# An attention and MLP layer whose first v tile is multiplied unsplit in plain float32

## The chip, the core and the metric

One core of a Trainium2 chip runs the whole kernel. The metric is the device time of one execution in microseconds (us); lower is better. The engines named below are TensorE (PE; its weight loads are PEld), VectorE (DVE), ScalarE (ACT), GpSimd (POOL) and SyncE (SP), which issues most transfers.

## What is computed

One layer on x (256 tokens by 1024), float32 throughout: an RMS norm with a gain row, causal attention over 16 heads with a relative-position bias, the residual, a second norm, a squared-ReLU MLP of width 4096, the residual, and a last norm. With 256 tokens there is one block of 256 keys, so the block-sparse attention of the reference comes down to the tokens' own causal block.

```python
def rmsnorm(x, g):
    y = x * lax.rsqrt(jnp.mean(x * x, axis=-1, keepdims=True) + NORM_EPS)
    return y * g
...
q, k, v = jnp.split(rmsnorm(h, norm_mix) @ w_in, 3, axis=-1)
...
h = h + (softmax(q @ k.T * dh ** -0.5 + bias, causal) @ v) @ w_out
h = h + square(relu(rmsnorm(h, norm_mlp) @ w_up)) @ w_down
return rmsnorm(h, final_norm)
```

## The kernel before

**Tokens and tiles.** The 256 tokens are two blocks of 128 (`TB`, index `tb`), the 1024 features eight blocks of 128 (`KB`, index `k`). Every weight matrix is read in tiles of 1 MB (1024 x 256 for the input projection) into one of four slots of `raw`. The input projection has 12 such tiles in the order of `IN_PARTS`: v, q, k of the first four heads (tiles 0, 1, 2), then q, k, v of the next four, and so on (tile `t` goes to slot `t % 4`).

**Split products.** A float32 weight tile isn't multiplied as it is. ScalarE casts each half tile to `w_hi` (type fp32r, L494; L577 for the very first half), VectorE forms `w_lo = raw - w_hi` (L672), and the activations are split likewise into high and low parts of `yT` (ScalarE L522, VectorE L724). A product is then three fp32r products: high by high, high by low, low by high. For v (L280, L281, L282) these are 24 products of 256 columns for each token block; for q and k (L297, L298) the high and low parts of y stand side by side in one product of 512 columns.

**The start.** SyncE issues, in this order, the gain row (4 KB, L187), x's first token block (512 KB, L188), the identity (64 KB, L189), half of v tile 0 (L190), x's second block (L191), the other half of tile 0 (L192), and then tiles 1, 2, 3 and on (L183), each later one waiting until the split of the tile that held its slot is done (`lo_done`). GpSimd's queue brings the three small tables of the bias. TensorE spreads the gain row over 128 partitions with two products of one row (K = 1, 512 columns, L416). VectorE and ScalarE each sum half of the squares of x's first block (L820, L508), ScalarE takes the root (L516), VectorE the reciprocal (L713) and `y = x * rstd * gain` in two halves (L718). TensorE transposes y in eight pieces (L250), ScalarE and VectorE split the result, and `v_unit` multiplies. In the midst of the first v unit TensorE transposes the second token block.

**What follows.** After the two v units TensorE forms the product of the bias tables (L423), then two q units and two k units of tiles 1 and 2 (`qk_unit`). Each unit accumulates in bank 0 or 1 (`UNIT`) and waits until the contents of that bank have been taken away (`unit_free`): for the first q unit, until ScalarE has copied v to `v_sb` (`v_copy`, L527). ScalarE switches its table from Sqrt to Exp (L581) after the splits of y and before the casts of tile 1. From there on the orders of all engines are written out by hand, one list of steps for each engine, tied by counting semaphores. The softmax of the first four heads (L742, L540, L758) begins within the second group's q units; the MLP is a loop over chunks of 256 hidden units (L342 is its main product).

```python
# scalar, before
nc.scalar.preload_act_table(ACT.Sqrt)
for tb in range(TB):
    norm_square(0, tb, 0, (x_loaded[tb], 16), ss_late)
    norm_root(0, tb, 0)
...
    yT_hi(0, tb)
nc.scalar.preload_act_table(ACT.Exp)
for half in range(2):
    hi_tile(1, half)
hi_tile(2, 0)
v_copy(0, 0)
```

Of the kernel before, what the change touches and what calls it, by code (L numbers as in the profile page):

```python
# [48 lines left out]
MLP0 = OUT0 + CHUNKS_OUT  # L49
IN_PARTS = [(0, "v"), (0, "q"), (0, "k")] + [(c, part) for c in range(1, CHUNKS_IN) for part in "qkv"]  # L50
# [26 lines left out]
def build(nc, x, rel_bias, norm_mix, norm_mlp, mlp_up, mlp_down, w_in, w_out, final_norm,  # L77
# [9 lines left out]
    with ExitStack() as ctx:  # L87
# [21 lines left out]
        oT = sb("oT", [P, PAIRS, 2, T], F32R)  # L109
        part = sb("part", [P, 2, T])  # L110
# [24 lines left out]
        BIAS = 2  # L135
# [10 lines left out]
        raw_first, gain_spread, ones_made = sem("raw_first"), sem("gain_spread"), sem("ones_made")  # L146
# [30 lines left out]
        def _(sp):  # L177
# [9 lines left out]
            nc.sync.dma_start(gain[0:1, :], norm_mix).then_inc(gain_first, 16)  # L187
            nc.sync.dma_start(h_sb[:, 0, :], x_rows[0]).then_inc(x_loaded[0], 16)  # L188
            nc.sync.dma_start(ident[:], identity).then_inc(ident_loaded, 16)  # L189
            nc.sync.dma_start(cols(raw, 0)[:, 0:4, :], w_in_v[:, 0:4, 2 * D:2 * D + CW]).then_inc(raw_first, 16)  # L190
            nc.sync.dma_start(h_sb[:, 1, :], x_rows[1]).then_inc(x_loaded[1], 16)  # L191
            nc.sync.dma_start(cols(raw, 0)[:, 4:8, :], w_in_v[:, 4:8, 2 * D:2 * D + CW]).then_inc(raw_full[0], 16)  # L192
            for t, (c, part) in enumerate(IN_PARTS):
                if t:
                    own = slice(PART_BASE[part] + c * CW, PART_BASE[part] + (c + 1) * CW)
                    load(t % SLOTS, w_in_v[:, :, own], 2 * (t - SLOTS) + 2 if t >= SLOTS else None)
            for q in range(CHUNKS_OUT):
                load(q, w_out_v[:, 2 * q:2 * q + 2, :], 2 * (OUT0 + q - SLOTS) + 2)
            with sp.Fori(0, CHUNKS_UP // 2) as i:
                for r in range(2):  # L200
                    load(2 * r, up_v[:, :, bass.ds(i * 2 * CW + r * CW, CW)], 8 * i + 26 + 4 * r)
                    load(2 * r + 1, down_v[:, bass.ds(i * 4 + 2 * r, 2), :], 8 * i + 28 + 4 * r)
# [10 lines left out]
        def _(pool):  # L213
            nc.gpsimd.dma_start(rel_sb[:], rel_bias).then_inc(tables_loaded, 16)
            nc.gpsimd.dma_start(onehot_sb[:], bucket_onehot).then_inc(tables_loaded, 16)
            nc.gpsimd.dma_start(fill_sb[:], causal_fill).then_inc(tables_loaded, 16)
# [23 lines left out]
        def _(pe):  # L240
# [23 lines left out]
            def v_unit(c, tb, first=False):  # L264
# [3 lines left out]
                if not first:  # L268
                    pe.wait_ge(lo_done, n + 2)
                    unit_free(n + tb)  # L270
# [3 lines left out]
                for k in range(KB):  # L274
                    if first and k % 4 == 0:
                        pe.wait_ge(ylo_done, 2 * tb + k // 4 + 1)
                        if k and tb == 0:
                            transposes(0, 1)
                        pe.wait_ge(lo_done, k // 4 + 1)
# [665 lines left out]
```

## Time and profile before

| | |
|---|---|
| median of 3 runs | 316.43 us (315.7 to 316.58) |
| profiled execution, first to last instruction (its span; its own time is known by this alone) | 314.9 us |
| TensorE busy | 301.6 us, 96% of the span |
| VectorE busy | 208.9 us, 66% |
| ScalarE busy | 160.7 us, 51% |
| GpSimd busy | 6.5 us, 2% |
| moved by DMA | 55.94 MB, 178 GB/s on the mean |

Times in the profile count from the start of the span. A row of the timeline gives the start, the duration, the engine, the line and operation with its output and inputs, how many instructions were merged, and in brackets the idle time ahead of it with what ended it. Matmuls overlap, so the distance of their starts tells more than their durations. A float32 product appears as two matmul records, an fp32r product and a transpose as one. "SPq" is the queue of SyncE; the time to landing runs from a transfer's issue to its completion.

### The profile page before, as it was taken

Reading aid. Unit: us, or ns where it says so; the run is one execution under the profiler, and the core shown is the slowest. Engines: PE = TensorE matmul, PEld = TensorE weight load, DVE = VectorE, ACT = ScalarE, POOL = GpSimd, SP = SyncE. Lnnn points to the kernel's source line nnn. Section 1 sums busy time; section 2 is a strip of 40 time slices with the busy share of each in tenths; the row PEclk is TensorE's granted clock in tenths of the full one; section 3 lists DMA queues with packets and bytes.
Section 4 is the critical chain, followed back from the end, with each engine's and each line's share of the span. In section 5 each row is a group of like instructions: output and inputs, shape, how many; then the busy total and the mean of one; then the engine's idle time right before and its main releaser. Section 6 shows DMA issues by size and latency. Waiting matters only on the chain.

```text
span 314.9 us, 4661 instructions
## 1 busy us (share of the span) xinstructions
PE 301.6 (96%) x1686; PEld 255.2 (81%) x1686; DVE 208.9 (66%) x398; ACT 160.7 (51%) x293; POOL 6.5 (2%) x14
## 2 busy tenths in 40 slices
PE   5699999999999999899999999999999999999992
PEld 2688888889889878898888888888888888888881
DVE  3677797675875849866855675585476558547554
ACT  2494584644744736454554464354446436444422
POOL 2002000000000000000000000000000000000000
PEclk9999999999999999999999999999999999999997
DMA  6989957455348034645656465645745556530003
GB/s 204 359 266 354 319 197 258 153 178 204 138 133 256 13 133 136 200 135 186 213 169 233 159 216 158 213 187 146 252 148 206 180 191 208 137 129 0 2 1 133
DMA packets 36592, 55.94 MB, mean 178 GB/s; under 512 B 1073, under 2 KB 29905, under 8 KB 36578
## 3 DMA queue, kind: packets, MB, share of 16 engines
q1 hardware_dynamic: 35586, 52.50, 50.9%
q0 software_dynamic: 992, 3.25, 3.2%
q8 instruction: 9, 0.15, 0.2%
q14 instruction: 5, 0.04, 0.0%
HBM read 54.67 MB, written 1.07 MB: 177 GB/s over the span
## 4 chain that ended last, share of the span: by engine, by line
PE 90%; DVE 4%; DMA 2%; ACT 2%; issue 1%; SPq 0%; DVEq 0%; ACTq 0%
PE bank L342 35%; PE bank L297 26%; PE bank L298 13%; PE bank L280 3%; PE bank L281 3%; PE bank L282 3%; DMA raw<-in_a_w_in_dram 2%; PE bank L380 1%; PE bank L318 1%; PE bank L381 1%; PE bank L332 1%; DVE w_lo L672 1%; PE bank L250 1%; PE bank L310 1%; PE bank L308 1%
## 5 line engine op out<-in xcount | busy, mean ns | idle before, releaser
L672 DVE TENSOR_TENSOR w_lo<-raw,w_hi 128x1024 fp32r<-128x1024 f32 x96 | 115.1, 1220 | 60.4 <-ACT w_hi L494 57.6
L297 PE MATMUL bank<-yT,w_hi 128*128 128x512 f32 x368 | 131.6, 400 | 0.1
L494 ACT CAST w_hi<-raw 128x1024 fp32r<-128x1024 f32 x95 | 96.8, 1048 | 53.1 <-PE bank L342 53.1
L298 PE MATMUL bank<-yT,w_lo 128*128 128x256 f32 x368 | 103.2, 280 | 0.0
L297 PEld LDWEIGHTS bank<-yT,w_hi 128*128 128x128 f32 x368 | 69.1, 188 | 18.4 <-issue 1.3
L342 PE MATMUL bank<-w_hi,hT 128*128 128x512 f32 x256 | 71.8, 390 | 0.0
L298 PEld LDWEIGHTS bank<-yT,w_lo 128*128 128x128 f32 x368 | 69.5, 189 | 0.5
L342 PEld LDWEIGHTS bank<-w_hi,hT 128*128 128x128 f32 x256 | 47.0, 188 | 9.7
L342 PE MATMUL bank<-w_lo,hT 128*128 128x512 f32 x128 | 40.2, 390 | 0.0
L342 PEld LDWEIGHTS bank<-w_lo,hT 128*128 128x128 f32 x128 | 24.0, 188 | 5.2
L553 ACT COPY part<-bank 128x256 f32<-128x256 f32 x30 | 11.2, 373 | 23.3 <-PE bank L298 23.3
L280 PE MATMUL bank<-w_hi,yT 128*128 128x256 f32 x64 | 19.5, 305 | 2.4 <-DVE yT L724 2.4
L342 PE MATMUL bank<-w_hi,oT 128*128 128x512 f32 x64 | 19.2, 398 | 0.0
L281 PE MATMUL bank<-w_lo,yT 128*128 128x256 f32 x64 | 18.9, 295 | 0.0
L282 PE MATMUL bank<-w_hi,yT 128*128 128x256 f32 x64 | 18.8, 294 | 0.0
L559 ACT CAST hT<-s_sb 128x256 fp32r<-128x256 f32 x32 | 13.0, 408 | 8.2 <-DVE s_sb L800 8.2
L540 ACT ACTIVATE probs<-probs,negmax 128x128 f32<-128x128 f32 (+1 forms) x32 | 14.2, 445 | 5.9 <-DVE negmax L742 5.7
L742 DVE CUSTOM_DVE_ANT_0 probs<-bank,bias_sb 128x128 f32<-128x128 f32 (+1 forms) x32 | 9.7, 349 | 9.5 <-PE bank L310 9.5
L280 PEld LDWEIGHTS bank<-w_hi,yT 128*128 128x128 f32 x64 | 13.1, 204 | 3.5 <-DVE yT L724 2.8
L795 DVE TENSOR_TENSOR z_sb<-bank,part 128x256 f32<-128x256 f32 x30 | 12.6, 421 | 4.6 <-ACT part L553 4.6
L805 DVE TENSOR_TENSOR hT<-s_sb,hT 128x256 fp32r<-128x256 f32 x32 | 13.4, 419 | 1.9 <-ACT hT L559 1.9
L800 DVE SCALAR_TENSOR_TENSOR s_sb<-z_sb 128x256 f32<-128x256 f32 x32 | 13.6, 425 | 1.1
(69 smaller groups left out, 240.4 us busy)
## 6 DMA issues: line engine op xcount, KB each, us to landing
raw<-in_mlp_up_dram SPq DMA_DIRECT2D x16, 1024.0 KB, 5.5
raw<-in_mlp_down_dram SPq DMA_DIRECT2D x16, 1024.0 KB, 4.8
raw<-in_a_w_in_dram SPq DMA_DIRECT2D x11, 1024.0 KB, 6.7
raw<-in_a_w_out_dram SPq DMA_DIRECT2D x4, 1024.0 KB, 4.8
bias_sb<-bias_by_distance POOLq DMA_DIRECT2D x4, 512.0 KB, 4.0
h_sb<-in_x_dram SPq DMA_DIRECT2D x2, 512.0 KB, 5.6
raw<-in_a_w_in_dram SPq DMA_DIRECT2D x2, 512.0 KB, 7.6
out_dram<-y_sb SPq DMA_DIRECT2D x4, 256.0 KB, 2.3
```

The source lines that it names most:

```text
L280: mm(acc, yT[:, k, HI, tok], wh[:, k, :], start=(k == 0), stop=False)
L281: mm(acc, yT[:, k, HI, tok], wl[:, k, :], start=False, stop=False)
L282: last = mm(acc, yT[:, k, LO, tok], wh[:, k, :], start=False, stop=(k == KB - 1))
L297: mm(dst[:], wh[:, k, own], yT[:, k, :, :], start=(k == 0), stop=False, skip_group_check=True)
L298: last = mm(dst[:, 0:T], wl[:, k, own], yT[:, k, HI, :], start=False, stop=(k == KB - 1), skip_group_check=True)
L342: last = mm(bank[ACC[tb][c]][:], lhs(l), w[:, r, c * 512:(c + 1) * 512], start=first, stop=(stop and l == LO))
L494: nc.scalar.copy(w_hi[:, slot, part_of], raw[:, slot, part_of]).then_inc(hi_done, 1)
L540: last = nc.scalar.activation(probs[:, s, own], probs[:, s, own], ACT.Exp, bias=negmax[:, s, tb:tb + 1], scale=-1.0, accum_out=rowsum[:, s ...
L559: nc.scalar.copy(hT[:, par, i, HI, :], s_sb[:, i, :]).then_inc(hhi_done, 1)
L672: v.tensor_tensor(w_lo[:, slot, own], raw[:, slot, own], f32(w_hi[:, slot, own]), ALU.subtract).then_inc(lo_done, 1)
L800: v.scalar_tensor_tensor(s_sb[:, i, :], z_sb[:, i, :], 0.0, z_sb[:, i, :], ALU.max, ALU.mult).then_inc(s_done, 1)
L805: v.tensor_tensor(hT[:, par, i, LO, :], s_sb[:, i, :], f32(hT[:, par, i, HI, :]), ALU.subtract).then_inc(hT_ready, 1)
```

## The change

Tile 0 (v of the first four heads) is no longer split. ScalarE copies the transposed y of both token blocks in float32 to a new tile `yF`, and `v_first` multiplies it with the raw tile in plain float32: one product where there were three. The splits of y into `yT` stay, for q and k. With that:

- SyncE issues x's two blocks first, then tile 0 in four pieces of 256 KB with a semaphore each, then tile 1 (q) in two halves. Tile 4, which goes to tile 0's slot, waits until both v units are done. The gain row and the identity are issued from ScalarE's queue, ahead of its first table load.
- A tile `warm` of ones is made by VectorE, and TensorE multiplies it with itself (128 x 128 by 256 columns, result unused) once before and once after the gain products.
- The bias product comes before the first v unit and uses bank 1; the second v unit waits until VectorE has read it. The first q unit waits for half a tile at a time.
- The squares of x's second block are summed by ScalarE alone. VectorE writes EPS into the place of its part.
- The counts of `lo_done` are lower by 2, since tile 0 has no split.

```diff
-            nc.sync.dma_start(gain[0:1, :], norm_mix).then_inc(gain_first, 16)
             nc.sync.dma_start(h_sb[:, 0, :], x_rows[0]).then_inc(x_loaded[0], 16)
-            nc.sync.dma_start(ident[:], identity).then_inc(ident_loaded, 16)
-            nc.sync.dma_start(cols(raw, 0)[:, 0:4, :], w_in_v[:, 0:4, 2 * D:2 * D + CW]).then_inc(raw_first, 16)
             nc.sync.dma_start(h_sb[:, 1, :], x_rows[1]).then_inc(x_loaded[1], 16)
-            nc.sync.dma_start(cols(raw, 0)[:, 4:8, :], w_in_v[:, 4:8, 2 * D:2 * D + CW]).then_inc(raw_full[0], 16)
+            for i in range(PIECES):
+                ks = slice(i * KB // PIECES, (i + 1) * KB // PIECES)
+                nc.sync.dma_start(cols(raw, 0)[:, ks, :], w_in_v[:, ks, 2 * D:2 * D + CW]
+                                  ).then_inc(v_piece[i] if i < PIECES - 1 else raw_full[0], 16)
+            nc.sync.dma_start(cols(raw, 1)[:, 0:4, :], w_in_v[:, 0:4, 0:CW]).then_inc(q_first, 16)
+            nc.sync.dma_start(cols(raw, 1)[:, 4:8, :], w_in_v[:, 4:8, 0:CW]).then_inc(raw_full[1], 16)
...
+                    if t == SLOTS:
+                        sp.wait_ge(unit_done, TB)
...
+            def v_first(tb):
+                acc = bank[UNIT[tb]][:, 0:CW]
+                wf = cols(raw, 0)
+                if tb == 1:
+                    pe.wait_ge(bias_vec, 1)
+                for k in range(KB):
+                    if k % 4 == 0:
+                        if k and tb == 0:
+                            transposes(0, 1)
+                        pe.wait_ge(yf_done, 2 * tb + k // 4 + 1)
+                    if tb == 0 and k % (KB // PIECES) == 0:
+                        i = k // (KB // PIECES)
+                        pe.wait_ge(v_piece[i] if i < PIECES - 1 else raw_full[0], 16)
+                    last = mm(acc, yF[:, k, tb * P:(tb + 1) * P], wf[:, k, :], start=(k == 0), stop=(k == KB - 1))
+                last.then_inc(unit_done, 1)
...
+            def idle_product():
+                mm(bank[IDLE][:, 0:256], warm[:, 0:P], warm[:], start=True, stop=True)
+
+            pe.wait_ge(warm_made, 1)
+            idle_product()
             pe.wait_ge(ones_made, 1)
             pe.wait_ge(gain_first, 16)
...
+            idle_product()
             transposes(0, 0)
-            v_unit(0, 0, True)
-            v_unit(0, 1, True)
-
-            pe.wait_ge(tables_loaded, 48)
+            pe.wait_ge(tables_loaded, 32)
             mm(bank[BIAS][0:HEADS, 0:BV], rel_sb[:], onehot_sb[:], start=True, stop=True).then_inc(bias_summed, 1)
+            v_first(0)
+            v_first(1)
...
+            nc.scalar.dma_start(gain[0:1, :], norm_mix).then_inc(gain_first, 16)
+            nc.scalar.dma_start(ident[:], identity).then_inc(ident_loaded, 16)
             nc.scalar.preload_act_table(ACT.Sqrt)
...
+            norm_square(0, 0, 0, (x_loaded[0], 16), ss_late)
+            norm_root(0, 0, 0)
+            act.wait_ge(x_loaded[1], 16)
+            act.wait_ge(ss_late, 1)
+            nc.scalar.activation(squares[:].rearrange("p b n -> p (b n)"), h_sb[:, 1, :], ACT.Square,
+                                 accum_out=stat[:, 1, SS0:SS0 + 1]).then_inc(ss_late, 1)
+            y_whole(0, 0)
+            y_whole(1, 0)
...
+            nc.scalar.activation(stat[:, 1, SD:SD + 1], stat[:, 1, SS0:SS0 + 1], ACT.Sqrt, scale=1.0 / D,
+                                 bias=stat[:, 1, PART_VAR:PART_VAR + 1]).then_inc(sd_done, 1)
+            yT_hi(0, 0)
+            act.wait_ge(q_first, 16)
+            nc.scalar.copy(w_hi[:, 1, 0:HALF], raw[:, 1, 0:HALF]).then_inc(hi_done, 1)
+            y_whole(0, 1)
+            y_whole(1, 1)
+            hi_tile(1, 1)
+            yT_hi(0, 1)
             nc.scalar.preload_act_table(ACT.Exp)
-            for half in range(2):
-                hi_tile(1, half)
+            v_copy(0, 0)
             hi_tile(2, 0)
-            v_copy(0, 0)
+            v_copy(0, 1)
             hi_tile(2, 1)
-            v_copy(0, 1)
...
+            norm_rows(0)
+            norm_rows(1)
+            dve.wait_ge(fill_loaded, 16)
             dve.wait_ge(bias_summed, 1)
...
+            yT_lo(0, 0)
+            lo_tile(1, 0)
+            lo_tile(1, 1)
+            yT_lo(0, 1)
```

## Rows read from the trace of the kernel before

**Rows 1.** The page: the chain that ended last, by engine.

```profile
PE 90%; DVE 4%; DMA 2%; ACT 2%; issue 1%; SPq 0%; DVEq 0%; ACTq 0%
```

**Rows 2.** Busy time by stretches: PE, PEld, DVE, ACT, POOL, granted clock, DMA share, GB/s.

```profile
10.00:20.00 10.00, 8.35 (x46) 7.94 (x47) 7.52 (x13) 6.56 (x11) 0.00 (x0) 1.00 1.10 350
20.00:30.00 10.00, 10.00 (x59) 8.20 (x58) 8.30 (x10) 6.47 (x10) 1.63 (x3) 1.00 0.88 283
```

**Rows 3.** The chain of waits from 0 to 24, in order: start, duration, what.

```profile
2.05 6.62 DMA raw<-in_a_w_in_dram
8.69 1.05 ACT w_hi L577
```

**Rows 4.** The timeline of TensorE, 0 to 24.

```profile
2.42 3.75 PE L416 MATMUL bank<-gain,ones 1*128 1x512 f32 x4 [2.42 <-DMA gain<-in_norm_mix_dram]
...
7.28 1.94 PE L250 MATMUL bank<-ident,y_sb 128*128 128x128 f32 x8 [1.11 <-DVE y_sb L718]
...
11.65 0.58 PE L280 MATMUL bank<-w_hi,yT 128*128 128x256 f32 x1 [2.43 <-DVE yT L724]
...
14.57 1.94 PE L250 MATMUL bank<-ident,y_sb 128*128 128x128 f32 x8
...
16.65 0.41 PE L281 MATMUL bank<-w_lo,yT 128*128 128x256 f32 x1
...
16.86 0.41 PE L282 MATMUL bank<-w_hi,yT 128*128 128x256 f32 x1
...
20.93 0.28 PE L280 MATMUL bank<-w_hi,yT 128*128 128x256 f32 x1
...
21.05 0.28 PE L281 MATMUL bank<-w_lo,yT 128*128 128x256 f32 x1
...
21.38 0.81 PE L423 MATMUL bank<-onehot_sb,rel_sb 32*16 32x384 f32 x2
...
22.13 0.50 PE L297 MATMUL bank<-yT,w_hi 128*128 128x512 f32 x1
```

**Rows 5.** The timeline of SyncE's issues, 0 to 4.

```profile
0.75 0.35 SPq L187 DMA_DIRECT2D gain<-in_norm_mix_dram  x1
...
1.16 0.38 SPq L188 DMA_DIRECT2D h_sb<-in_x_dram  x1
...
3.55 0.53 SPq L183 DMA_DIRECT2D raw<-in_a_w_in_dram  x1
```

**Rows 6.** Transfers issued in 1.5 to 2 and in 3.5 to 3.9: KB, us to landing.

```profile
h_sb<-in_x_dram SPq DMA_DIRECT2D x1, 512.0 KB, 3.6
ident<-in_identity_dram SPq DMA_DIRECT2D x1, 64.0 KB, 3.5
...
raw<-in_a_w_in_dram SPq DMA_DIRECT2D x1, 1024.0 KB, 11.0
```

**Rows 7.** The timeline of ScalarE and VectorE, 0 to 24.

```profile
6.38 1.41 DVE L718 SCALAR_TENSOR_TENSOR y_sb<-h_sb,stat,bank 128x512 f32<-128x512 f32 x2
...
9.64 1.06 ACT L522 CAST yT<-bank 128x512 fp32r<-128x512 f32 x2
9.77 1.23 DVE L672 TENSOR_TENSOR w_lo<-raw,w_hi 128x1024 fp32r<-128x1024 f32 x1 [1.98 <-ACT w_hi L577]
...
10.91 1.28 DVE L724 TENSOR_TENSOR yT<-bank,yT 128x512 fp32r<-128x512 f32 x2
...
17.15 1.28 ACT L581 ACT_TABLE_LOAD   x1
...
18.44 2.95 ACT L494 CAST w_hi<-raw 128x1024 fp32r<-128x1024 f32 x3
...
21.30 0.35 ACT L527 COPY v_sb<-bank 128x256 f32<-128x256 f32 x1
```

**Rows 8.** ScalarE's casts after the k units; the load issued at 24.63: us to landing.

```profile
34.02 2.94 ACT L494 CAST w_hi<-raw 128x1024 fp32r<-128x1024 f32 x3
...
raw<-in_a_w_in_dram SPq DMA_DIRECT2D x1, 1024.0 KB, 6.7
```

More of the change, by code:

```diff
@@ L134, in build @@
         GAIN = [2, 3]
-        BIAS = 2
+        BIAS = 1
+        IDLE = 7
         ACC = [[0, 1], [2, 3]]
@@ L274, in v_unit @@
                 for k in range(KB):
[L275 to L279, printed above, removed]
                     mm(acc, yT[:, k, HI, tok], wh[:, k, :], start=(k == 0), stop=False)
@@ L283, in v_unit, with qk_unit, feature_unit @@
                 last.then_inc(unit_done, 1)
-            def qk_unit(c, part, i):
+            def qk_unit(c, part, i, first=False):
                 n = unit_of(c, part)
-                pe.wait_ge(lo_done, n + 2)
+                if first:
+                    pe.wait_ge(ylo_done, 2 * TB)
+                pe.wait_ge(lo_done, n + 2 - 2 * WHOLE - first)
                 unit_free(n + i)
-                feature_unit(bank[UNIT[i]], n // 2 % SLOTS, i).then_inc(unit_done, 1)
-            def feature_unit(dst, slot, i):
+                feature_unit(bank[UNIT[i]], n // 2 % SLOTS, i, first).then_inc(unit_done, 1)
+            def feature_unit(dst, slot, i, first=False):
                 wh, wl = cols(w_hi, slot), cols(w_lo, slot)
@@ L296, in feature_unit @@
                 for k in range(KB):
+                    if first and k == 4:
+                        pe.wait_ge(lo_done, 2)
                     mm(dst[:], wh[:, k, own], yT[:, k, :, :], start=(k == 0), stop=False, skip_group_check=True)
@@ L415, in _ @@
             for b in range(2):
-                last = mm(bank[GAIN[b]][:], ones[:], gain[0:1, b * 512:(b + 1) * 512], start=True, stop=True)
-            last.then_inc(gain_spread, 1)
+                mm(bank[GAIN[b]][:], ones[:], gain[0:1, b * 512:(b + 1) * 512], start=True, stop=True
+                   ).then_inc(gain_spread, 1)
+            idle_product()
             transposes(0, 0)
-            v_unit(0, 0, True)
-            v_unit(0, 1, True)
-            pe.wait_ge(tables_loaded, 48)
+            pe.wait_ge(tables_loaded, 32)
             mm(bank[BIAS][0:HEADS, 0:BV], rel_sb[:], onehot_sb[:], start=True, stop=True).then_inc(bias_summed, 1)
+            v_first(0)
+            v_first(1)
             for part in "qk":
                 for i in range(2):
-                    qk_unit(0, part, i)
+                    qk_unit(0, part, i, part == "q" and i == 0)
             for c in range(1, CHUNKS_IN):
@@ L832, in _ @@
                                    ).then_inc(bias_vec, 1)
-            lo_tile(2, 1)
+            yT_lo(0, 0)
+            lo_tile(1, 0)
+            lo_tile(1, 1)
+            yT_lo(0, 1)
+            for half in range(2):
+                lo_tile(2, half)
             lo_tile(3, 0)
```

89 lines of the change are left out of this document (43 added, 46 removed).

## The prediction

> **What bounds the kernel now.** I read the page's first and fourth parts first: TensorE stands for 90% of the chain that ended last, VectorE, the next, for 4% [rows 1]. So any time by which TensorE's dense stream begins earlier should come off the end, unless a later stage gives it back. The table of stretches shows that the stream is dense once it runs: 10.00 us of work in the 10 us from 20 on [rows 2]. Before that it is not. The chain of waits at the start goes over a transfer of the first v tile (2.05 to 8.67), a cast (8.69) and the split [rows 3], and reaches the first q product, which TensorE's timeline has at 22.13 [rows 4]. **22.13 is the number to move.** From there four q and k units run back to back, and the chain next leaves TensorE at about 34.
>
> What fills 2.4 to 22.13 on TensorE is in its timeline [rows 4]: gain products 2.42 to 6.17, eight transposes 7.28 to 9.22, nothing until 11.65, then split v products with eight more transposes at 14.57. One split product of 256 columns starts every 0.21 us at 16.65 and every 0.12 us at 20.93: 256 columns at 1.2 and at 2.4 GHz. The step from one to the other falls near 17.5, 5.9 us after the products began at 11.65. The first two busy stretches, 3.75 and 1.94 us with a gap of 1.1 between them, had not brought it.
>
> **The change, part by part.**
>
> *Order of loads.* SyncE no longer issues the gain row ahead of x, so x's first block is issued 0.41 us earlier (0.75 instead of 1.16) and lands 3.6 us later [rows 5, 6], at 4.36. Tile 1 (the first q tile) was issued at 3.55 and took 11.0, landing at 14.55 [rows 5, 6]. The bytes ahead of it in the queue stay nearly the same (1 MB of x, 1 MB of v tile), starting 0.41 earlier: its second half lands near 14.1. The transfers run at 350 GB/s there [rows 2], so 512 KB are 1.5 us and 256 KB 0.75: the first q half lands at **12.6**, the v pieces at 8.9, 9.6, 10.4 and 11.1 (each 0.75 ahead of the next, the last 1.5 ahead of the q half), x's second block between 5.9 (x's first plus 1.5) and 8.1. I allow 0.7 us either way for the q half. Splitting the v tile in four adds two issues of 0.4 us on SyncE, and the q half one; transfers queued there wait much longer than that, so I cost them at nothing. If SyncE were the limit, they would cost 1.3 us.
>
> *Gain and identity on ScalarE's queue.* Two issues of about 0.4 us (bounds from the SyncE rows 0.35 and 0.53 [rows 5]) ahead of ScalarE's first table load. The load then ends near 2.8 instead of 2.0; ScalarE waits for x until 4.4. Hidden, with 1.5 us of cover. Gain was issued at 0.75 in both cases, so the gain products stay at 2.42; identity took 3.5 to landing [rows 6], so it is there before the first transpose at 7.
>
> *Small things on VectorE.* Two more memsets (0.2 to 0.5 us together by the nearest short rows) lie in its wait for x. The bias vector's work moves to about 12, its store and load with it; they are needed by the softmax, near 34 before. The bias product itself moves ahead of v; its two small tables, whose loads are unchanged and first in GpSimd's queue, I take as landed by 9. GpSimd's queue loses nothing: only the third semaphore differs.
>
> *First rows and the idle products.* x's first block landed at 4.77 and the first half of y was ready at 7.09 (6.38 and half of 1.41), the second 0.7 later [rows 7]: now 6.7 and 7.4. The second idle product stands behind the gain products: at 1.2 GHz four passes of 0.213 are 0.85, so 6.17 to 7.03, and the transposes wait 0.3 us for it. They end at 8.97, or by 8.0 if the clock is up. The first idle product lies in TensorE's wait for gain.
>
> *The whole product.* A float32 product of 256 columns should be four passes: the gain products take 3.75 us for two of 512 columns at the low clock, 0.94 per 256; the 384-column bias product occupies 0.75 us at the high clock (21.38 to 22.13), 0.50 per 256 [rows 4]. Lower ends from the split rows are 4 x 0.213 = 0.85 and 4 x 0.107 = 0.43. I take 0.85 and 0.45, so eight products are 6.8 or 3.6 us, against 24 split ones at 5.1 or 2.9. TensorE itself thus does *more* work, 1.4 us for both units at the high clock and 3.4 at the low; what it gets is that it need not wait for cast and split, and that VectorE and ScalarE lose two w_lo (1.23 each) and two w_hi (1.05), and gain four copies of y (0.5 to 0.6 each) [rows 7].
>
> *ScalarE's new order decides when q can start.* The first q half of w_hi waits for its landing at 12.6, and behind it in ScalarE's order stand: the second pair of y copies (1.06 the pair), the other w_hi half, the pair of yT high parts, the Exp table load (1.28) and the copy of v out of bank 0 (0.35), which the first q unit needs because it writes that bank. 12.6 + 1.05 + 1.06 + 1.05 + 1.06 + 1.28 + 0.35 = 18.45, with seams of some 0.05 each **18.7** [rows 3, 7]. VectorE's end is near it: w_hi ready at 15.85, w_lo to 17.1, two yT low parts (1.28 the pair) to 18.5. Work ahead of 12.6 fits: square of x's second block, copies, root, y by 11.8 to 12.8, so even x at 8.1 does not move 12.6.
>
> The table load is the one price of that sum that looks cheap: the row says 17.15 to 18.43, and the cast behind it starts at 18.44 [rows 7], so 1.28 is all of it. The Trainium skill, ScalarE: Activation LUTs, section "Rules for kernel authors", budgets about 2.7 us for a switch of table set. By that figure q would start at 20.1 and the saving would be 2.0; the row decides.
>
> *TensorE in that time.* From 7.03 at the low clock throughout: transposes 1.9, bias product 1.5 (twice 0.75), four products 3.4, transposes 1.9, four 3.4, second unit 6.8: 18.9 us, ending at 25.9. If the clock rises at R, the rest halves: end = (25.9 + R) / 2. With R at 8.3 (5.9 us after the busy stretch that now begins at 2.4) the arithmetic gives 17.1, and the waits for y and its copies push that to 17.6: below 18.7. Up to R = 11.5 ScalarE's chain sets the end.
>
> *Behind q's start.* Order and work are those of before. ScalarE and VectorE begin the units with a lag of 1 to 2 us, but each unit of 2.9 us (four from 22.13 to about 33.7) asks of them one half of w_hi (1.05) or w_lo (1.23) and one smaller instruction, so I cost it at nothing; without that slack it would be up to 1 us. The load of tile 4 now waits until TensorE has read the raw v tile (17.7), lands near 23 and is needed at 25. Tile 6 took 24.63 to 31.3 for the last of three casts that run from 34.02 to 36.96 [rows 8]; it moves with the work. The next place where the chain leaves TensorE is the first of those casts, at 34.02, which follows the last k unit, so it shifts too.
>
> **Sum:** 22.13 - 18.7 = 3.4 us earlier. The span 314.9 becomes 311.5. The runs' median is 316.43, 1.5 above that span; the same saving gives **313.0**. Ends of this case: the q half 0.7 or a little more earlier, where TensorE's 17.6 bounds it, gives 4.5 saved (311.9); 0.7 later, 2.7 (313.7).
>
> **The rivals.** A measurement of this kernel can tell about 0.3% (0.95 us) from no change.
>
> 1. *As summed, or with the clock rising a little later.* If the K=1 gain products do not raise the clock and only what follows 7.03 does, R = 12.9 and q starts at 19.4: 313.7. Chance 0.50 for the first, 0.20 for this. For: the new stretch from 2.42 on has no gap longer than 0.3 us, where before it had gaps of 1.1 and 2.4.
>
> 2. *The idle products and transposes count for nothing.* The clock then rises 5.9 us after the first v product at 10.5, R = 16.4, and q starts at 21.1: saved 1.0, **315.4**. Against: the rise at 17.5 came with eight transposes among the last three us before it [rows 4]. The Trainium skill, TensorE: Matmul & The Clock Gate, Part 4, says that transposes do not count as engine activity in the way products do; that rule would make this rival true. Chance 0.13.
>
> 3. *Saved at the start, given back later.* The lag of VectorE and ScalarE, or a late tile, makes q and k units wait, and the softmax's chain starts where it did: **316.4**. For: VectorE is 83% busy from 20 to 30 [rows 2]. Against: the margins above, 2 us or more each. Chance 0.10.
>
> 4. *Slower: float32 products hold TensorE at 1.2 GHz.* Place: the two v units; price: they end at 25.9, and the q units then run 5.9 us at the low clock, 3.0 us lost, where before they ran fast. 25.9 + 3.0 - 22.13 = 6.8: **323.2**. It decides from R = 18.4 on, where (25.9 + R) / 2 passes 22.13. For: no row shows the clock rising in a stretch of plain float32 products, and the gain products, 3.75 us of them, did not raise it. Against: the transposes in the last stretch are float32 too. Chance 0.07.
>
> **How the numbers follow.** Faster by over 0.3% (below 315.5): the two parts of the first case and most of the second, 0.81. Within: the third and a rest of the second, 0.12. Slower: the fourth, 0.07. The range runs from 311.8 (early landing) to 315.6 (late clock), leaving out cases three and four and a little at the low end.
>
> **What would show it.** The first q product near 18.7 (17.7 to 19.5); v products 0.43 to 0.45 us apart from the start, and the same in the second unit; ScalarE's w_hi of tile 1 starting on a landing near 12.6; the wait ahead of the first q unit ending on v_sb or yT, not on w_lo. Wrong would be: v products at 0.85 for a unit or more (cases 2, 4), gaps among the q and k units (case 3), or the q half landing after 13.3.

## The result, and the profile after

The changed kernel takes 314.81 us (median of 7 runs, 314.56 to 315.25) against 316.44 (7 runs, 315.7 to 316.86): a ratio of 0.9954, 95% interval 0.9937 to 0.9970. It is faster by 1.6 us where 3.4 were forecast: inside the range, the right sign, and less than half of the forecast saving.

The spans of the two profiled executions differ by more, 314.9 against 312.8. Runs of these kernels are about 1.8 us longer than their spans (the profiled one of the changed kernel took 314.56 us for 312.8, and was the shortest of its seven); by that offset the profiled one of before was among its longer ones. So the profile shows some 2.1 us, of which the medians keep 1.6.

The page of the changed kernel, TensorE's busy time and the chain by engine, beside [rows 1]:

```profile
PE 304.3 (97%) x1674; PEld 255.4 (82%) x1674; DVE 205.9 (66%) x395; ACT 161.5 (52%) x295; POOL 6.5 (2%) x14
...
PE 97%; DVE 2%; ACT 0%; issue 0%; DVEq 0%
```

TensorE is busy for 304.3 us of a span that is 2.1 shorter, 2.7 us more than before; the chain now lies on it for 97% instead of 90%. The rest is in the chain of waits from 0 to 21 (start, duration, what), which answers to [rows 3]:

```profile
1.20 1.22 PE bank L441 x2
2.42 3.71 PE bank L448 x4
6.13 1.15 PE bank L441 x2
7.28 1.71 PE bank L262 x8
8.98 1.39 PE bank L453 x2
10.37 3.71 PE bank L290 x8
14.08 0.99 PE bank L262 x8
15.07 5.18 PE bank L290 x24
20.26 0.23 PE bank L324
```

Where the chain of before went over a transfer, a cast and a split, this one is TensorE alone from 1.2 us on: idle product, gain products, idle product, transposes, bias product, four v products, transposes, twelve v products, q. The same stretch in TensorE's timeline, beside [rows 4]:

```profile
8.91 1.46 PE L453 MATMUL bank<-onehot_sb,rel_sb 32*16 32x384 f32 x2
...
10.30 3.78 PE L290 MATMUL bank<-raw,yF 128*128 128x256 f32 x8
...
13.88 1.20 PE L262 MATMUL bank<-ident,y_sb 128*128 128x128 f32 x8
...
14.91 5.35 PE L290 MATMUL bank<-raw,yF 128*128 128x256 f32 x24
...
19.91 0.58 PE L324 MATMUL bank<-yT,w_hi 128*128 128x512 f32 x1
```

Compare the records of the float32 products: the first four (eight records) take 3.78 us, and the records start 0.43 apart; the other twelve (24 records) take 5.35, and theirs start 0.21 apart (the last record of a merged row ends later than the next row starts). Eight transposes take 1.94 us in [rows 4] and 1.20 here, with a low and a high part among them. So TensorE ran at 1.2 GHz for the bias product, the first four v products and the first few transposes, and went to 2.4 near **14.2 us**. My sum held for a rise by 11.5. The first q product comes at 19.91, not at 18.7. The column of the granted clock doesn't show this rise: it reads 1.00 in every stretch of the start of both kernels ([rows 2] has 1.00 from 10 to 20), while the products run at half the rate. So I read the level here from how far apart the products start.

ScalarE's timeline, beside [rows 7], shows the part that I had taken for the bound:

```profile
4.25 0.63 ACT L541 ACTIVATE squares<-h_sb 128x512 f32<-128x512 f32 x1 [1.26 <-DMA h_sb<-in_x_dram]
...
5.89 1.06 ACT L617 ACTIVATE squares<-h_sb 128x1024 f32<-128x1024 f32 x1 [0.36 <-DMA h_sb<-in_x_dram]
...
9.70 1.06 ACT L561 CAST yT<-bank 128x512 fp32r<-128x512 f32 x2
...
11.60 1.05 ACT L627 CAST w_hi<-raw 128x1024 fp32r<-128x1024 f32 x1 [0.83 <-DMA raw<-in_a_w_in_dram]
...
14.68 1.07 ACT L555 COPY yF<-bank 128x512 f32<-128x512 f32 x2 [2.04 <-PE bank L262]
...
17.69 1.28 ACT L632 ACT_TABLE_LOAD   x1
...
18.99 0.37 ACT L566 COPY v_sb<-bank 128x256 f32<-128x256 f32 x1
```

The q half is cast at 11.60 after a wait of 0.83 for its transfer; then ScalarE waits 2.04 us *for TensorE's transposes* ahead of the y copies. The transfer itself (KB, us to landing), issued at 3.70:

```profile
raw<-in_a_w_in_dram SPq DMA_DIRECT2D x1, 512.0 KB, 7.9
```

It landed at 11.6, 1.0 earlier than summed. From 19.91 on nothing is lost. The first softmax step on VectorE, before and after, from the two timelines:

```profile
38.50 0.28 DVE L742 CUSTOM_DVE_ANT_0 probs<-bank,bias_sb 128x128 f32<-128x128 f32 x1
```

```profile
36.36 0.29 DVE L791 CUSTOM_DVE_ANT_0 probs<-bank,bias_sb 128x128 f32<-128x128 f32 x1
```

38.50 lies 16.4 us behind the q start of 22.13, and 36.36 lies 16.5 behind 19.91; what follows to the end of the span is 276.4 us in both.

### The profile page after: what moved, and what is told of

Same layout as the page of the kernel before. It is cut to its first block, busy times and chain, and to the rows that moved or that the text cites. A ratio compares the mean times of both kernels' runs of the same rounds, so it can differ in the third digit from the quotient of the medians.

```text
span 312.8 us, 4637 instructions
## 1 busy us (share of the span) xinstructions
PE 304.3 (97%) x1674; PEld 255.4 (82%) x1674; DVE 205.9 (66%) x395; ACT 161.5 (52%) x295; POOL 6.5 (2%) x14
## 4 chain that ended last, share of the span: by engine, by line
PE 97%; DVE 2%; ACT 0%; issue 0%; DVEq 0%
PE bank L369 35%; PE bank L324 28%; PE bank L325 14%; PE bank L290 3%; PE bank L303 2%; PE bank L305 2%; PE bank L304 2%; PE bank L345 1%; PE bank L407 1%; PE bank L262 1%; PE bank L408 1%; PE bank L448 1%; PE bank L359 1%; PE bank L337 1%; PE bank L335 1%; PE bank L441 1%
## 5 line engine op out<-in xcount | busy, mean ns | idle before, releaser
L721 DVE TENSOR_TENSOR w_lo<-raw,w_hi 128x1024 fp32r<-128x1024 f32 x94 | 112.9, 1221 | 60.9 <-ACT w_hi L527 59.9
L527 ACT CAST w_hi<-raw 128x1024 fp32r<-128x1024 f32 x93 | 94.8, 1048 | 53.9 <-PE bank L369 53.1
L579 ACT ACTIVATE probs<-probs,negmax 128x128 f32<-128x128 f32 (+1 forms) x32 | 14.2, 445 | 5.9 <-DVE negmax L791 5.7
L844 DVE TENSOR_TENSOR z_sb<-bank,part 128x256 f32<-128x256 f32 x30 | 12.6, 421 | 4.6 <-ACT part L592 4.6
L369 PEld LDWEIGHTS bank<-w_hi,oT 128*128 128x128 f32 x64 | 11.7, 188 | 2.7 <-issue 0.5
L303 PE MATMUL bank<-w_hi,yT 128*128 128x256 f32 x48 | 13.9, 290 | 0.0
L305 PE MATMUL bank<-w_hi,yT 128*128 128x256 f32 x48 | 13.6, 283 | 0.0
L304 PE MATMUL bank<-w_lo,yT 128*128 128x256 f32 x48 | 13.6, 283 | 0.0
```

The lines of the kernel that those rows point to most:

```text
L303: mm(acc, yT[:, k, HI, tok], wh[:, k, :], start=(k == 0), stop=False)
L304: mm(acc, yT[:, k, HI, tok], wl[:, k, :], start=False, stop=False)
L305: last = mm(acc, yT[:, k, LO, tok], wh[:, k, :], start=False, stop=(k == KB - 1))
L369: last = mm(bank[ACC[tb][c]][:], lhs(l), w[:, r, c * 512:(c + 1) * 512], start=first, stop=(stop and l == LO))
L527: nc.scalar.copy(w_hi[:, slot, part_of], raw[:, slot, part_of]).then_inc(hi_done, 1)
L579: last = nc.scalar.activation(probs[:, s, own], probs[:, s, own], ACT.Exp, bias=negmax[:, s, tb:tb + 1], scale=-1.0, accum_out=rowsum[:, s ...
```

## The experiments

Theory A: the saving fell short because TensorE's clock rose late, and it did so because neither the one-row gain products nor the small bias product bring it up. Rivals: the idle products decide; the number of rows doesn't matter; a later stage gives time back. For each run I read when the first q product starts (q) and when the first softmax step starts (s). Ratios are against the kernel before, timed on the same chip; e1 to e4, e5 to e8, e9 and e10, and e11 and e12 ran on four different chips, so runs of different groups are compared by ratio. The changed kernel itself was not timed again in these groups. A theory B comes up from e5 on: once the clock is up early, the loads of tiles 4 to 6 set the start of the softmax.

| run | q | s | median us | ratio (95%) |
|---|---|---|---|---|
| before | 22.13 | 38.50 | 316.44 | 1 |
| changed | 19.91 | 36.36 | 314.81 | 0.9954 (0.9937 to 0.9970) |
| e1 no idle products | 20.38 | 36.64 | 314.53 | 0.9946 (0.9932 to 0.9959) |
| e2 gain products on 128 rows | 16.67 | 35.19 | 312.77 | 0.9883 (0.9867 to 0.9899) |
| e3 bias product late | 18.84 | 35.22 | 312.99 | 0.9892 (0.9877 to 0.9907) |
| e4 split kept, new order of loads | 21.45 | 37.83 | 315.77 | 0.9990 (0.9980 to 1.0000) |
| e5 e2 and e3 | 17.32 | 33.88 | 312.12 | 0.9886 (0.9863 to 0.9908) |
| e6 e2, MLP gain load late | 18.12 | 34.75 | 311.14 | 0.9850 (0.9827 to 0.9873) |
| e7 five idle products, bias late | 19.10 | 35.47 | 313.85 | 0.9941 (0.9917 to 0.9965) |
| e8 e3, no idle products | 18.56 | 34.74 | 312.94 | 0.9902 (0.9881 to 0.9923) |
| e9 e8, MLP gain load late | 18.05 | 34.22 | 313.02 | 0.9902 (0.9878 to 0.9925) |
| e10 gain row into a cleared tile | 21.93 | 38.30 | 315.93 | 0.9994 (0.9979 to 1.0009) |
| e11 gain row copied, MLP gain load late | 16.92 | 33.30 | 311.85 | 0.9876 (0.9856 to 0.9895) |
| e12 gain row copied | 17.70 | 34.07 | 311.79 | 0.9872 (0.9852 to 0.9892) |

In every one of these profiles the span ends 276.3 to 276.4 us after s, so all of the difference lies ahead of the softmax. In all but e2 s lies 16.2 to 16.6 behind q; in e2 18.5.

### e1: no idle products

```diff
-            pe.wait_ge(warm_made, 1)
-            idle_product()
...
-            idle_product()
             transposes(0, 0)
```

> The changed kernel without the two idle products. In the changed kernel TensorE's products went from 1.2 to 2.4 GHz near 14.2 us and the first q product came at 19.9. Theory A (the clock answers to the dense 128-row products from the v unit on, the idle products do nothing): the clock still rises near 14.2, q still starts at 19.7 to 19.9, time 314.5 to 314.9. Rival (the idle products bring the rise forward): the rise comes near 17.5 as in the kernel before, q starts near 21.5, time about 316.4.

TensorE's timeline in this run:

```profile
9.75 3.78 PE L290 MATMUL bank<-raw,yF 128*128 128x256 f32 x8
13.32 1.91 PE L262 MATMUL bank<-ident,y_sb 128*128 128x128 f32 x8
15.03 5.70 PE L290 MATMUL bank<-raw,yF 128*128 128x256 f32 x24
```

All eight transposes at 13.32 are slow (1.91), and so are the first one or two records behind them (5.70 us for 24 records instead of 5.35): the clock rose near 15.4. The time is 314.53, a ratio of 0.9946 against 0.9954. The rival is out, and theory A's time holds, though the rise came 1 us later than it said and q at 20.38, not by 19.9. The idle products are worth nothing that the ratios can tell; the one behind the gain products also holds up the transposes, which start at 6.49 here and at 7.07 with it.

### e2: gain products on 128 rows

```diff
-                mm(bank[GAIN[b]][:], ones[:], gain[0:1, b * 512:(b + 1) * 512], start=True, stop=True
+                mm(bank[GAIN[b]][:], warm[:, 0:P], warm[:], start=True, stop=True
```

> The changed kernel with the two gain products made from the tile of ones on all 128 rows instead of one row (the gain row is left out of the first norm). Same length on TensorE, 3.8 us. Theory A (one row counts little for the clock, 128 rows count fully): TensorE is at 2.4 GHz by 8 to 11 us, q starts at 17.8 to 18.7, bound by ScalarE's chain of casts and copies, time 313.0 to 313.8. Rival (the number of rows does not matter): rise near 14.2, q at 19.9, time 314.8.

```profile
2.48 3.63 PE L448 MATMUL bank<-warm 128*128 128x512 f32 x4
5.90 0.73 PE L441 MATMUL bank<-warm 128*128 128x256 f32 x2
6.64 1.22 PE L262 MATMUL bank<-ident,y_sb 128*128 128x128 f32 x8
7.80 0.81 PE L453 MATMUL bank<-onehot_sb,rel_sb 32*16 32x384 f32 x2
8.54 1.99 PE L290 MATMUL bank<-raw,yF 128*128 128x256 f32 x8
```

The same length of work, the same place, but 128 rows in place of one (`warm` is 512 columns wide here, and the gain row is left out of the first norm). Behind it, in the timeline above, everything is fast: the idle product 0.73 instead of 1.22, the transposes 1.22 instead of 1.91, the bias product 0.81 instead of 1.46, four v products in 1.99 instead of 3.78. The clock rose near 6, not near 14, and so before TensorE had touched y (transposes from 6.64): the missing gain row can't be the reason. Theory A holds for the number of rows. q came even earlier than it said, at 16.67, and the time, 312.77, lies just below its 313.0 to 313.8.

But q is 3.2 us earlier than in the changed kernel, and s only 1.2. What took 2 us back shows in the same run: in the chain of waits, which goes over one transfer up to the cast of tile 6, and in ScalarE's timeline, the casts of tiles 4, 5 and 6.

```profile
19.98 12.97 DMA raw<-in_a_w_in_dram
```

```profile
25.68 1.05 ACT L527 CAST w_hi<-raw 128x1024 fp32r<-128x1024 f32 x1 [2.80 <-DMA raw<-in_a_w_in_dram]
...
29.96 2.00 ACT L527 CAST w_hi<-raw 128x1024 fp32r<-128x1024 f32 x2 [1.53 <-DMA raw<-in_a_w_in_dram]
32.97 1.05 ACT L527 CAST w_hi<-raw 128x1024 fp32r<-128x1024 f32 x1 [1.01 <-DMA raw<-in_a_w_in_dram]
```

ScalarE waits 2.80, 1.53 and 1.01 us for transfers. That is rival 3 of the prediction, which doesn't occur in the changed kernel (one such wait, 0.7 us, and s - q unchanged) but waits right behind it.

### e3 and e8: the bias product after the v units, with and without idle products

```diff
-        BIAS = 1
+        BIAS = 2
...
-                if tb == 1:
-                    pe.wait_ge(bias_vec, 1)
...
-            pe.wait_ge(tables_loaded, 32)
-            mm(bank[BIAS][0:HEADS, 0:BV], rel_sb[:], onehot_sb[:], start=True, stop=True).then_inc(bias_summed, 1)
             v_first(0)
             v_first(1)
+            pe.wait_ge(tables_loaded, 32)
+            pe.wait_ge(y_done, 2 * TB)
+            mm(bank[BIAS][0:HEADS, 0:BV], rel_sb[:], onehot_sb[:], start=True, stop=True).then_inc(bias_summed, 1)
```

VectorE's step on its result moves behind the first half split of tile 2, as before the change.

> The changed kernel with the bias product (32 rows, 16 columns of weights, 1.5 us) after both v units instead of ahead of them. Theory A (the small product breaks the dense stretch that the clock answers to): the rise comes at about 11 us, q starts near 18.7, time 313.6. Rival (it counts like any other): the rise stays near 14.2; v starts 1.4 us earlier and the product, now at the high clock, costs 0.75 instead of 1.46, so q starts near 19.5 to 19.9, time 314.4 to 314.8.

> The changed kernel with the bias product late and no idle product. Theory A (the idle product behind the gain products is part of the dense stretch that raised the clock at 11): the rise slips to 13 to 15, q starts at 19.5 to 20.2, time 313.8 to 314.5. Rival (idle products do nothing, here as in the changed kernel): rise at 10.5 to 11.5, q near 18.8, time 312.9 to 313.2.

TensorE in e3, then in e8:

```profile
7.22 1.91 PE L262 MATMUL bank<-ident,y_sb 128*128 128x128 f32 x8
8.96 3.15 PE L288 MATMUL bank<-raw,yF 128*128 128x256 f32 x8
11.94 1.04 PE L262 MATMUL bank<-ident,y_sb 128*128 128x128 f32 x8
12.82 5.34 PE L288 MATMUL bank<-raw,yF 128*128 128x256 f32 x24
```

```profile
3.14 3.75 PE L444 MATMUL bank<-gain,ones 1*128 1x512 f32 x4 [3.14 <-DMA gain<-in_norm_mix_dram]
6.82 2.03 PE L262 MATMUL bank<-ident,y_sb 128*128 128x128 f32 x8
8.64 3.20 PE L288 MATMUL bank<-raw,yF 128*128 128x256 f32 x8
11.67 1.04 PE L262 MATMUL bank<-ident,y_sb 128*128 128x128 f32 x8
```

In both, the first four v products take some 3.2 us where all slow is 3.78 and all fast 1.99, and the transposes behind them are fast (1.04): the clock rose between 11 and 11.5, about 3 us earlier than in the changed kernel. The v products start only 1.3 us earlier (8.96 against 10.30), so the bias product costs the clock more than its own length. Theory A's claim on the bias product holds: q at 18.84 where 18.7 was expected, and 312.99 us where 313.6 was. On the idle product it falls. e8 has none, and its clock rises as early (q at 18.56, ratio 0.9902 against 0.9892).

e8 also says something on transposes. The Trainium skill, TensorE: Matmul & The Clock Gate, Part 4, has it that transposes do not count as engine activity in the way products do. By that rule the rise in e8 should be tied to its v products alone, which began at 8.64; it came under 3 us after them, while in the kernel before it took 5.9 us from 11.65 [rows 4]. One difference is the 1.9 us of transposes right ahead of them in e8. But the products are of another kind, too (whole float32 against split), and in e8 the gain products and transposes run on into the v products with no gap, where the kernel before had idled for 2.4 us. And in e1 the rise near 15.4 came 5.7 us after the first v product at 9.75, though eight transposes had ended 1.3 us ahead of that product and eight more lay in between. These rows don't settle the rule.

### e4: the split kept, the loads in the new order

```diff
-            nc.sync.dma_start(gain[0:1, :], norm_mix).then_inc(gain_first, 16)
             nc.sync.dma_start(h_sb[:, 0, :], x_rows[0]).then_inc(x_loaded[0], 16)
-            nc.sync.dma_start(ident[:], identity).then_inc(ident_loaded, 16)
+            nc.sync.dma_start(h_sb[:, 1, :], x_rows[1]).then_inc(x_loaded[1], 16)
             nc.sync.dma_start(cols(raw, 0)[:, 0:4, :], w_in_v[:, 0:4, 2 * D:2 * D + CW]).then_inc(raw_first, 16)
-            nc.sync.dma_start(h_sb[:, 1, :], x_rows[1]).then_inc(x_loaded[1], 16)
...
+            nc.scalar.dma_start(gain[0:1, :], norm_mix).then_inc(gain_first, 16)
+            nc.scalar.dma_start(ident[:], identity).then_inc(ident_loaded, 16)
             nc.scalar.preload_act_table(ACT.Sqrt)
```

> The kernel before with the v tile still split, but x's two blocks loaded first and gain and identity on ScalarE's queue. Theory A (most of the gain came from not waiting for cast and split, and from x's second block): the first y is 0.5 us earlier, the first v half lands 0.5 to 1 us later, so the v units and q start within 0.5 us of the kernel before, time 316.0 to 316.6. Rival (the order of loads made the gain): q starts near 20 to 21, time 314.8 to 315.3.

q at 21.45, 0.7 us earlier where at most 0.5 was expected, ratio 0.9990 (0.9980 to 1.0000): 0.3 us, at the edge of what can be told. The median, 315.77, is 0.2 below theory A's range and 0.5 above the rival's. The order of loads is not where most of the gain is. Between e4 and e8 stand the whole product, with what goes with it on ScalarE and VectorE, the v tile in four pieces and the q tile in halves, while the bias product stands after v in both: 0.9990 to 0.9902, **2.8 us**. That is what the unsplit product brings, with what goes with it, where nothing spoils it. The bias product's new place takes back 1.4 to 2.0 of it (0.9946 against 0.9902 without idle products, 0.9954 against 0.9892 with them).

### e7: five idle products ahead of the gain products

```diff
             pe.wait_ge(warm_made, 1)
-            idle_product()
+            for _ in range(5):
+                idle_product()
...
-            idle_product()
             transposes(0, 0)
```

(On top of e3.)

> The changed kernel with the bias product late, and five idle products ahead of the gain products instead of one before and one after (nothing left out). Theory A (dense 128-row products raise the clock, one-row gain products and the small bias product do not help): the rise comes between 4 and 8 us, the gain products then take 1.9 us instead of 3.8 and end by 7.5, q starts at 16.5 to 17.5, the loads bind after that, softmax near 35.2, time 312.6 to 313.1. Rival (idle products are of no use to the clock): rise at 11 or later, y later by 2 us, time 314 or more.

```profile
1.20 4.33 PE L439 MATMUL bank<-warm 128*128 128x256 f32 x10 [1.20 <-DVE warm L865]
5.46 1.98 PE L447 MATMUL bank<-gain,ones 1*128 1x512 f32 x4
7.60 1.64 PE L262 MATMUL bank<-ident,y_sb 128*128 128x128 f32 x8 [0.16 <-DVE y_sb L766]
9.03 3.34 PE L288 MATMUL bank<-raw,yF 128*128 128x256 f32 x8
12.20 1.04 PE L262 MATMUL bank<-ident,y_sb 128*128 128x128 f32 x8
```

The idle products did raise the clock: the last of them and the gain products run fast (1.98 for what took 3.75). Then it **fell again**. The first four v products, at 9.03, take 3.34, nearly all slow, and it is up again by 12.2. Here the granted clock shows it too. It is the third number from the end in these rows of busy time by stretches (the layout is that of [rows 2]): 1.00 up to 8.5 and 0.50 from there; from 12.0 on it is 1.00 again.

```profile
8.00:8.50 0.50, 0.45 (x5) 0.22 (x3) 0.23 (x1) 0.23 (x1) 0.00 (x0) 1.00 1.05 338
8.50:9.00 0.50, 0.50 (x4) 0.43 (x3) 0.00 (x0) 0.35 (x1) 0.00 (x0) 0.50 1.10 363
```

Between the two levels lie the gain products, 2 us of one-row products, a gap of 0.16, and transposes that slow down on the way (1.64 for eight). Behind gain products on 128 rows the clock stayed up through the same transposes (e2). So five idle products in a row raised the clock where one before and one after the gain products did not, and it was lost again behind the one-row products. The expectation's q of 16.5 to 17.5 did not come: 19.10, 313.85 us, ratio 0.9941. Two of the ten runs took 315.6 and 315.9, the others 313.0 to 314.4; no trace shows what was different in the two. Theory A had the first half right and had not thought of the second.

### e5, e6 and e9: what binds once the clock is up early

e5 is e2 and e3 together. e6 is e2, and e9 is e8, each with this:

```diff
-            pool.wait_ge(y_done, 2 * TB)
-            nc.gpsimd.dma_start(gain[:], norm_mlp.partition_broadcast(P).rearrange("p a d -> p (a d)")
-                                ).then_inc(gain_next, 16)
...
                 pool.wait_ge(biased, 4 * a)
                 tiles(a)
+                if a == 1:
+                    nc.gpsimd.dma_start(gain[:], norm_mlp.partition_broadcast(P).rearrange("p a d -> p (a d)")
+                                        ).then_inc(gain_next, 16)
```

> Both edits together: the gain products on 128 rows (the gain row is left out of the first norm) and the bias product after the v units. Theory B (once the clock is up early, the loads of tiles 4 to 6 set the start of the softmax): the clock rises near 5.9, q starts at 15.5 to 16.7, but the first softmax step stays at 34.8 to 35.5 as with either edit alone, time 312.5 to 313.0. Rival (each clock microsecond still pays): softmax at 34.0 or earlier, time 311.6 or less.

> The 128-row gain products again (gain row left out of the first norm), and the 512 KB load of the MLP norm's gain row moved behind the second bias tile, out of the stretch in which tiles 4 to 6 load. Theory B (bandwidth of 350 GB/s through tile 6 is the bound): tile 6's cast starts 1.0 to 1.5 us earlier than the 32.97 of the 128-row run, the softmax starts near 34, time 311.3 to 312.0. Rival (something else gives the time back): softmax near 35.2, time 312.5 to 313.0.

> The run with the bias product late and no idle product, with the MLP norm's gain load moved behind the second bias tile as well. Theory (that run showed no wait of ScalarE for a tile, so there is no bandwidth to win): q near 18.6, softmax near 34.7, time 312.8 to 313.1, the same as without the move. Rival (the 512 KB delay the tiles there too): softmax near 34.0, time 312.0 to 312.4.

e5 is a miss for theory B: q came at 17.32, later than the 15.5 to 16.7 expected, and yet s at 33.88, not at 34.8 to 35.5, and ScalarE waited for no tile of `raw` between 15 and 45. That the bias tile's 512 KB, which load later with the bias product late, no longer stand ahead of tiles 4 to 6 would explain it, but this is only argued. The median, 312.12, is a little below theory B's 312.5, but the ratio, 0.9886, is that of e2. So the profiled execution gained over that of e2, and the ratios cannot tell the two kernels apart.

e6 seems better than e2: 0.9850 (0.9827 to 0.9873) against 0.9883 (0.9867 to 0.9899), 1.0 us, though the intervals overlap a little and the chips differ, with ScalarE's waits for tiles down from 5.3 us in all to 1.6. Its profiled execution was the longest of its six (312.91; the others 311.0 to 311.8): the gain row landed only at 3.3, and the clock rose near 9. s at 34.75 is therefore not the typical one, and theory B's figure for it isn't tested; the time, 311.14, lies just below what it gave. The ratio of e9 is as expected: 0.9902, the same as e8 (its profiled execution had s at 34.22, 0.5 earlier, which the medians don't keep). So moving those 512 KB seems to pay where q starts early with the bias product ahead of v, and doesn't where no tile is late.

e2 and e5 also show how far a rise scatters. Up to the transposes TensorE does the same in both, and its products start at the same times up to 5.90, yet the clock rose near 6 in e2 and near 7.5 in e5 (idle product 0.73 and 1.06, transposes 1.22 and 1.50). One execution places a rise to about 1.5 us, then. The difference between e1 (15.4) and the changed kernel (14.2) lies within that; that between those two and e3, e8 and e9 (11 to 11.5, and near 10.8 in e9) does not.

### e10, e11 and e12: the same with nothing left out

e2, e5 and e6 leave out the gain row. e10 to e12 keep it, with the bias product late. In e10 VectorE clears the gain tile, the row is loaded into it behind that, and the gain products go over all its 128 rows. In e11 and e12 the row is loaded first, as in the changed kernel, and VectorE copies it into a cleared tile `gz`:

```diff
+            v.memset(gz[:], 0.0).then_inc(gz_zeroed, 1)
...
+            dve.wait_ge(gain_first, 16)
+            dve.wait_ge(gz_zeroed, 1)
+            for b in range(2):
+                v.tensor_copy(gz[0:1, b * 512:(b + 1) * 512], gain[0:1, b * 512:(b + 1) * 512]).then_inc(gz_ready, 1)
...
-                mm(bank[GAIN[b]][:], ones[:], gain[0:1, b * 512:(b + 1) * 512], start=True, stop=True
+                pe.wait_ge(gz_ready, b + 1)
+                mm(bank[GAIN[b]][:], warm[:, 0:P], gz[:, b * 512:(b + 1) * 512], start=True, stop=True
```

Three idle products stand ahead of the gain products in all three, none behind. e10 and e11 have the late load of the MLP norm's gain as well.

> A version that leaves nothing out: VectorE clears the gain tile, the gain row is loaded behind that into its first row, three idle products fill TensorE until it lands near 4, and the gain products then run over all 128 rows (127 of them zero); bias product late, MLP norm's gain load late. Theory A (128-row products raise the clock whatever their values): the rise comes at 5 to 7, gain products end by 7, q starts at 16.7 to 17.5, softmax at 33.2 to 34.0, time 311.0 to 312.0. Rival (rows of zeros do not count as activity, as one row does not): the rise comes at 11 or later, the gain products end near 8 and y is late, q at 19 or later, time 313 or more.

> The gain row loaded first again (landing near 2.4), copied by VectorE into the first row of a cleared 128-row tile (done by 3.6, in VectorE's wait for x), three idle products before, the gain products over 128 rows of that tile; bias product late, MLP norm's gain load late. Nothing left out. Theory A (rows of the array in use raise the clock, whatever their values): the rise comes near 5.9 as in the runs with ones on 128 rows, q starts at 16.5 to 17.5, softmax at 33.0 to 34.0, time 311.0 to 311.8. Rival (rows of zeros do not count): the rise comes near 11, gain products end at 7.3, q at 18.7 to 19.3, time 313.0 to 313.5.

> The same without the move of the MLP norm's gain load. Theory B (with q this early the loads are the next bound, and those 512 KB stand among them): 0.3 to 1.0 us slower than with the move. Rival (with the bias product late the loads keep up, as in the run with both early edits): the same within 0.3 us.

The gain products in e10:

```profile
7.19 3.75 PE L447 MATMUL bank<-gain,warm 128*128 128x512 f32 x4 [3.07 <-DMA gain<-in_norm_mix_dram]
```

The gain row, issued at 2.25 instead of 0.74, behind both blocks of x and the first piece of v on SyncE's queue and the identity on its own, landed at 7.1: 4.9 us for 4 KB where 1.6 to 2.6 had done in the other runs. TensorE stood still for 3 us, y came late, and the kernel is no faster than before the change (0.9994). I had put the landing near 4. q at 21.93 and 315.93 us are what the rival on rows of zeros gave (19 or later, 313 or more), but for this other reason. On the clock the run says little: behind 3 us of idle time the gain products ran at the low level throughout, and the rise came by 12.7. Against e11 the late row costs 3.7 us, 1.3 of q's 5.0 by the slower gain products. TensorE in e11:

```profile
3.92 2.48 PE L448 MATMUL bank<-gz,warm 128*128 128x512 f32 x4
6.61 1.29 PE L263 MATMUL bank<-ident,y_sb 128*128 128x128 f32 x8 [0.21 <-DVE y_sb L767]
7.91 1.99 PE L289 MATMUL bank<-raw,yF 128*128 128x256 f32 x8
9.75 1.31 PE L263 MATMUL bank<-ident,y_sb 128*128 128x128 f32 x8
```

Gain products 2.48 (3.75 slow, 1.98 fast), then transposes and v products fast: the rise came within the gain products, so 127 rows of zeros seem to serve the clock as 128 rows of ones did in e2. In e11 only about 1 us of these products lies ahead of the rise, behind three idle products. e12 says more, where the same products take 3.26 and so ran at the low level for some 2.5 us before the rise:

```profile
3.92 3.26 PE L449 MATMUL bank<-gz,warm 128*128 128x512 f32 x4
```

In both the clock stayed up behind them, where it fell behind the one-row products in e7. The direct counterpart, three idle products and then one-row gain products, was not run. q at 16.92 and s at 33.30 are as expected; the time, 311.85, is at the upper end of theory A's range (311.8). e12 gives the same ratio without the move (0.9872 against 0.9876), so theory B's 0.3 to 1.0 us did not show, and the rival holds. By their ratios both beat the changed kernel by 2.5 us and the kernel before by 4.0.

## Why the prediction was right and wrong, point by point

- **Right: the number to move.** q's start moved from 22.13 to 19.91, and the softmax and the end of the span moved with it to 0.1 us. Nothing was given back later (rival 3), in the changed kernel.
- **Wrong: the step "TensorE in that time", with R = 8.3.** I had let the busy stretch that the clock answers to begin at 2.4, with the one-row gain products, and let the bias product stand in it. R was 14.2. e2 shows that the gain products did not serve (the same length on 128 rows brings R to about 6), e3 and e8 that the bias product interrupts (R = 11 to 11.5 with it out of the way). I had a row that showed it and read past it: 3.75 us of gain products and 1.94 of transposes had not raised the clock of the kernel before [rows 4], which I set down as a matter of the gap between them. So TensorE's work, which the sum had ending at 17.6, ended last and set q's start, and not ScalarE's chain with its 18.7. That the one-row products might not serve stood in the prediction as the second part of its first case, with a chance of 0.20 and R = 12.9; the bias product stood nowhere.
- **Right: the sum with R.** (25.9 + 14.2) / 2 = 20.1, measured 19.91. The part of the first case with R = 12.9 and the second rival with 16.4 enclose it.
- **Wrong by 1 us, without effect here: ScalarE's chain.** The q half landed at 11.6, not 12.6, and the chain behind the cast's start was 5.6 us in e2 (cast at 10.90, copy of v done at 16.52), not 6.1. It sets q at 16.67 in e2 and nowhere in the changed kernel. The table load was 1.28, as in [rows 7], and not the 2.7 us or so that the Trainium skill, ScalarE: Activation LUTs, section "Rules for kernel authors", budgets for a switch.
- **Right: products of 0.85 and 0.43 to 0.45 us**, 0.43 and 0.21 a record. Eight at the high clock take 3.5. Rival 4 (float32 products hold the clock down) is out: the clock rose among them and stayed.
- **Not foreseen: that the bias product's place matters.** I had costed it as 1.5 us of work on a line that ScalarE bound. It cost 1.46 us at the low clock where 0.74 do at the high (18.16 to 18.90 in e3's chain of waits), and the clock came some 3 us later; 1.4 to 2.0 us in the end.
- **Costed at nothing, and rightly:** the issues on ScalarE's queue, the memsets, the issues of the pieces. The table load still ended before x came (ScalarE waits 1.26 us for x at 4.25), and the q half landed no later. e4 gives 0.3 us for the order of loads.
- **The size.** The profiles give 2.1 us against 3.4; the medians 1.6, since the profiled execution of before was a long one. I took the difference to one profile's span over to the median as it stood.

Open: what in the bias product sets the clock back, its 32 rows, its 16 columns or both; it was moved, not varied. Open too why a rise scatters by some 1.5 us between executions that begin alike; each kernel has one profiled execution.

## What to carry to other kernels

An unsplit float32 product costs TensorE more (3.5 us against 2.9 for a unit at the high clock) and still wins where the engine otherwise waits for cast and split; 2.8 us here, between e4 and e8. At the head of a kernel TensorE's clock is part of the critical path: look in the trace at what the engine did before the clock rose, and keep products on one or a few rows out of that stretch, or spread them over all rows. A 4 KB row that the first steps need belongs ahead of the large loads.

## What the runs showed of the hardware that I had not expected

- The clock falls in the midst of busy TensorE. In e7 it was at 2.4 GHz at 5.46 (gain products 1.98) and at 1.2 by 9.03 (four float32 products in 3.34), with a granted clock of 0.50 from 8.5; between lay two products on one row and eight transposes, with about 0.2 us of idle time.
- Rows of zeros seem to serve: the clock rose within gain products in which 127 of 128 rows of one operand are zero, and stayed up behind them (e11, 2.48 us for them; e12, 3.26).
- The rise scatters by some 1.5 us between executions that begin alike: near 6 and near 7.5 in e2 and e5.
- The time to landing of a 4 KB row went from 1.6 to 2.6 us to 4.9 when it was issued 1.5 us later, behind 1 MB of x and more on another queue and 64 KB on its own (e10).
